# Three runs of matrix products whose first two weight blocks are loaded in the block before

**Profiler page.** How to read it: one execution, slowest core, us unless ns; L and a number is a source line. 1 busy time by engine, 2 the same in 40 slices (tenths; PEclk the granted TensorE clock), 3 DMA queues, 4 the chain that set the end, 5 groups by cost and what they waited for, 6 DMA issues and landing times. The chain is left out here.

```text
span 3201.4 us, 40245 instructions
## 1 busy us (share of the span) xinstructions
PE 2800.8 (87%) x17297; PEld 2187.0 (68%) x17297; DVE 1592.0 (50%) x2116; ACT 872.6 (27%) x1114; POOL 402.0 (13%) x376
## 2 busy tenths in 40 slices
PE   7999997788587669999998979589999659889997
PEld 5888874777462458788886863368888436668886
DVE  5555455666744453465545225654264536353342
ACT  3222244111234112322213233332222333332221
POOL 1111001111001210021100001212030100021110
PEclk9999998999797789999998987789999779989999
DMA  5554520000120012355553310123244200222331
GB/s 161 162 161 158 174 89 21 3 3 3 35 73 20 0 60 92 99 158 165 158 165 124 104 31 2 53 66 112 92 138 132 59 30 2 92 66 92 96 102 53
DMA packets 267299, 272.78 MB, mean 85 GB/s; under 512 B 10559, under 2 KB 248102, under 8 KB 266927
## 3 DMA queue, kind: packets, MB, share of 16 engines
q1 hardware_dynamic: 251760, 208.32, 21.3%
q0 software_dynamic: 15360, 61.87, 5.8%
HBM read 268.07 MB, written 2.10 MB: 84 GB/s over the span
## 5 line engine op out<-in xcount | busy, mean ns | idle before, releaser
L851 DVE TENSOR_TENSOR mlp_wl<-mlp_raw,mlp_wh 128x2048 fp32r<-128x2048 f32 x74 | 190.0, 2567 | 280.4 <-ACT mlp_wh L745 280.4
L851 DVE TENSOR_TENSOR mix_wl<-mix_raw,mix_wh 128x2048 fp32r<-128x2048 f32 (+2 forms) x66 | 153.2, 2321 | 236.2 <-ACT mix_wh L745 236.1
L665 PE MATMUL mix_ps<-h_mix_hi,mix_wh 128*128 128x512 f32 x624 | 245.2, 393 | 9.0 <-ACT mix_wh L745 9.0
L667 PE MATMUL mix_ps<-h_mix_lo,mix_wh 128*128 128x512 f32 x624 | 243.7, 391 | 0.0
L745 ACT ACTIVATE mix_wh<-mix_raw 128x2048 fp32r<-128x2048 f32 (+2 forms) x66 | 117.6, 1781 | 236.0 <-PE mix_ps L671 162.1
L745 ACT ACTIVATE mlp_wh<-mlp_raw 128x2048 fp32r<-128x2048 f32 x74 | 140.5, 1899 | 144.0 <-PE mlp_ps L671 88.8
L665 PE MATMUL ffn_ps<-h_rw_hi,ffn_wh 128*128 128x512 f32 x448 | 175.3, 391 | 0.0
L667 PE MATMUL ffn_ps<-h_rw_lo,ffn_wh 128*128 128x512 f32 x448 | 174.3, 389 | 0.0
L671 PE MATMUL mix_ps<-h_mix_hi,mix_wl 128*128 128x512 f32 x624 | 154.2, 389 | 0.0
L665 PE MATMUL mlp_ps<-view,mlp_wh 128*128 128x512 f32 x384 | 150.1, 391 | 0.0
L667 PE MATMUL mlp_ps<-view,mlp_wh 128*128 128x512 f32 x384 | 149.5, 389 | 0.0
(11 more groups left out here) (566 smaller groups left out, 6065.4 us busy)
## 6 DMA issues: line engine op xcount, KB each, us to landing
mlp_raw<-in_mlp_w SPq DMA_DIRECT2D x64, 1024.0 KB, 5.3
ffn_sraw<-in_ada_w POOLq DMA_DIRECT2D x34, 768.0 KB, 5.2
ffn_raw<-in_ffn_w_gu SPq DMA_DIRECT2D x44, 512.0 KB, 5.1
mix_raw<-in_ffn_w_gu SPq DMA_DIRECT2D x44, 512.0 KB, 4.6
mix_sraw<-in_ada_w POOLq DMA_DIRECT2D x22, 768.0 KB, 5.2
mix_raw<-in_a_w_in SPq DMA_DIRECT2D x12, 1024.0 KB, 5.3
mix_sraw<-in_kv_ada_w POOLq DMA_DIRECT2D x12, 768.0 KB, 5.0
ffn_raw<-in_w_in SPq DMA_DIRECT2D x8, 1024.0 KB, 5.2
```

Source lines behind the costliest of these rows:

```text
L665: nc.tensor.matmul(ps[:, it.banks[t], :], w(h, k, t), xh[:, k, :], start=it.first and k == it.k0, stop=False)
L667: nc.tensor.matmul(ps[:, it.banks[t], :], w(h, k, t), xl[:, k, :], start=False, stop=False)
L851: nc.vector.tensor_tensor(slot(wl, it), slot(raw, it), slot(wh, it).bitcast(F32), ALU.subtract)\
```

**Starting point.**

| what | value |
|---|---|
| time before, median of 3 | 3196.14 us (3194.76 to 3200.9) |
| profiled execution, its own time | 3203.16 us |
| its span | 3201.4 us |
| mean granted TensorE clock | 0.923 |
| TensorE busy (matmul) | 2800.8 us, 87% |
| VectorE busy | 1592.0 us, 50% |
| ScalarE busy | 872.6 us, 27% |
| weights of `mlp0` and `mlp1`: item of 1024 KB, median from issue to landing | 5.3 us |

**Computes.**

```python
# first block: x -> x + 0.5*swiglu; then
u_hy, u_rw, g_hy, g_rw = jnp.split(h @ w_in, split_at, axis=-1)
y_hy = _hyena_branch(u_hy, ...)
y_rw = _rwkv7_branch(u_rw, ...)          # ends in a group norm
merged = sigmoid(g_hy) * y_hy + sigmoid(g_rw) * y_rw
x = x + merged @ w_out
x = x + 0.5 * _swiglu(_rmsnorm(x, ffn2_norm), ffn2_w_gu, ffn2_w_down)
# second block, layer 0: mLSTM heads, then (hh * sigmoid(og)) @ w_out, then
y = jnp.square(jax.nn.relu(h @ w1)) @ w2
# second block, layer 1: causal attention o, then o @ w_out, then the same kind of MLP
```

**Modification.** The ring of each of the three runs is now allocated before the block that stands ahead of it, and the loads of items 0 and 1 are issued by SyncE in that block: in the RWKV group norm for `hy_in`, in the mLSTM heads for `mlp0`, in the attention for `mlp1`. That block waits on SyncE for both loads before it ends. The run then begins its own loads with item 2, and ScalarE does not wait for items 0 and 1. Between the mLSTM heads and `mlp0` stands one more block, the head norm and gate, which is unchanged. The group norm is called from the Hyena branch, after the ring of `hy_in` is allocated; the order of the blocks is the same. The input parts of `mlp0` now lie in the memory named `h_mix` and no longer in `h_ml`.

```diff
--- before.py
+++ after.py
@@
...
-def lay_out(steps):
+def lay_out(steps, ahead=0):
...
@@
...
                     it.fresh = gi == 0 and st.parts is not None
-                    loads[it.n % 2] += 32 if pair else 16
-                    it.loaded = loads[it.n % 2]
+                    if it.n >= ahead:
+                        loads[it.n % 2] += 32 if pair else 16
+                    it.loaded = loads[it.n % 2] if it.n >= ahead else None
                     it.earlier = [user.get(b) for b in banks]
...
@@
...
-def dense_buffers(nc, stack, tag):
+def ring_memory(nc, stack, tag):
+    return stack.enter_context(nc.sbuf_tensor(f"{tag}_raw", [P, 2, 2 * DT * P], F32))
+def ring_place(raw, it):
+    return raw[:, it.n % 2, 0:(it.k1 - it.k0) * it.wide].rearrange("p (k n) -> p k n", n=it.wide)
+def weights_of(it):
+    st, ks = it.gemm, slice(it.k0, it.k1)
+    at = it.gi * L if st.kind == "tokens" else it.js[0] * P
+    return st.w.rearrange("(k p) n -> p k n", p=P)[:, ks, at:at + it.wide]
+class Ahead:
+    def __init__(self, steps, raw, n=2):
+        self.items, self.raw, self.n = lay_out(steps, n), raw, n
+    def load(self, sp, arrived):
+        for it in self.items[:self.n]:
+            sp.dma_start(ring_place(self.raw, it), weights_of(it)).then_inc(arrived, 16)
+    def arrive(self, sp, arrived):
+        sp.wait_ge(arrived, 16 * self.n)
+def dense_buffers(nc, stack, tag, raw=None):
     b = Kept()
-    b.raw = stack.enter_context(nc.sbuf_tensor(f"{tag}_raw", [P, 2, 2 * DT * P], F32))
+    b.raw = ring_memory(nc, stack, tag) if raw is None else raw
     b.wh, b.wl = (stack.enter_context(nc.sbuf_tensor(f"{tag}_{n}", [P, 2, 2 * DT * P], F32R)) for n in ("wh", "wl"))
...
@@
-def dense(nc, e, tag, steps, buf):
-    items = lay_out(steps)
+def dense(nc, e, tag, steps, buf, ahead=None):
+    items = ahead.items if ahead else lay_out(steps)
+    begun = ahead.n if ahead else 0
     gemms = [st for st in steps if isinstance(st, Gemm)]
...
@@
...
         def _(sp):
-            for it in items:
+            for it in items[begun:]:
                 st = it.gemm
...
@@
...
                 else:
-                    at = it.gi * L if st.kind == "tokens" else it.js[0] * P
-                    sp.dma_start(slot(raw, it), st.w.rearrange("(k p) n -> p k n", p=P)
-                                 [:, ks, at:at + it.wide]).then_inc(loaded[it.n % 2], 16)
+                    sp.dma_start(slot(raw, it), weights_of(it)).then_inc(loaded[it.n % 2], 16)
         @block.tensor
...
@@
...
             def upper(it):
-                act.wait_ge(loaded[it.n % 2], it.loaded)
+                if it.loaded is not None:
+                    act.wait_ge(loaded[it.n % 2], it.loaded)
                 if it.n >= 2:
...
@@
...
-def hyena_branch(nc, e, I, h, buf, z2):
+def hyena_branch(nc, e, I, h, buf, z2, previous):
     uc, u = floats(e, 24, 12), floats(e, 8, 12)
...
@@
...
     with ExitStack() as s:
-        dense(nc, e, "hy_in", steps, buf(s, "hy_in"))
+        ahead = Ahead(steps, ring_memory(nc, s, "hy_in"))
+        previous(ahead)
+        dense(nc, e, "hy_in", steps, buf(s, "hy_in", ahead.raw), ahead=ahead)
     with ExitStack() as s:
...
@@
...
-def rwkv_group_norm(nc, e, y, bonus, g):
+def rwkv_group_norm(nc, e, y, bonus, g, ahead):
     with ExitStack() as s:
...
         m_done, cen_ready, sq_ready, v_done = sem("m_done"), sem("cen"), sem("sq"), sem("v_done")
-        inv_ready, rs_ready, steps = sem("inv"), sem("rs_ready"), sem("steps")
+        inv_ready, rs_ready, steps, arrived = sem("inv"), sem("rs_ready"), sem("steps"), sem("arrived")
         block = s.enter_context(nc.Block())
+        @block.sync
+        def _(sp):
+            ahead.load(sp, arrived)
+            ahead.arrive(sp, arrived)
         @block.tensor
...
@@
...
     rwkv_scan(nc, e, I, rkv, lw, a, kk, y)
-    rwkv_group_norm(nc, e, y, bonus, g)
+    return bonus, g
...
@@
...
-def mlstm_heads(nc, e, I, qk, v, rows, ccol, out, inv):
+def mlstm_heads(nc, e, I, qk, v, rows, ccol, out, inv, ahead):
@@
...
                                                        sem("out_done"), sem("steps"))
-        squared, mean_done = sem("squared"), sem("mean_done")
+        squared, mean_done, arrived = sem("squared"), sem("mean_done"), sem("arrived")
         block = s.enter_context(nc.Block())
...
@@
...
             sp.dma_start(causal[:, :], I["c_causal"]).then_inc(loaded, 16)
+            ahead.load(sp, arrived)
+            ahead.arrive(sp, arrived)
         @block.tensor
...
@@
...
-def mla_attention(nc, e, I, qn, qr, kn, kr, v, out):
+def mla_attention(nc, e, I, qn, qr, kn, kr, v, out, ahead):
     H = B_HEADS
...
@@
...
         p_normed, turned, pT_ready, used = sem("p_normed"), sem("turned"), sem("pT_ready"), sem("used")
-        out_done, steps = sem("out_done"), sem("steps")
+        out_done, steps, arrived = sem("out_done"), sem("steps"), sem("arrived")
         block = s.enter_context(nc.Block())
...
@@
...
             sp.dma_start(mask[:, :], I["c_causal_row"]).then_inc(loaded, 16)
+            ahead.load(sp, arrived)
+            ahead.arrive(sp, arrived)
         @block.tensor
...
@@
...
                     cosr, sinr, qn, qr)
-    mla_attention(nc, e, I, qn, qr, kn, kr, v, y)
+    return lambda ahead: mla_attention(nc, e, I, qn, qr, kn, kr, v, y, ahead)
...
@@
...
         x = e.x[:, :, :]
-        buf = lambda stack, tag: dense_buffers(nc, stack, tag)
+        buf = lambda stack, tag, raw=None: dense_buffers(nc, stack, tag, raw)
         ff, t = [tiles_of(e, 0, D_FF // P), tiles_of(e, D_FF // P, D_FF // P)], floats(e, 0, DT)
...
@@
...
                 dense(nc, e, "ffn1", steps + [mix, rw_in], buf(s3, "ffn1"))
-        rwkv_branch(nc, e, I, rkv, yw)
+        bonus, g = rwkv_branch(nc, e, I, rkv, yw)
         w = I["a_w_in_2"][0]
...
@@
...
             h = two_parts(nc, s2, "h_mix", DT)
-            hyena_branch(nc, e, I, h, buf, z2)
+            hyena_branch(nc, e, I, h, buf, z2, lambda ahead: rwkv_group_norm(nc, e, yw, bonus, g, ahead))
             gates = I["w_in"][:, N_HY + N_RW:N_HY + N_RW + 2 * D]
...
@@
...
             inv = floats(e, 0, H)
-            mlstm_heads(nc, e, I, qk, v, rows, ccol, y, inv)
-            head_norm_gate(nc, e, y, inv, og)
-        with ExitStack() as s2:
-            h = two_parts(nc, s2, "h_ml", DT)
             cut_h = Cut(y, H, h)
...
@@
...
             q_a = Gemm(I["b_w_q_a_2"][0], DT, h, Q_LORA // P, "copy", dst=cq, parts=norm)
-            dense(nc, e, "mlp0", [cut_h, ml_out] + mlp + [norm, q_a], buf(s2, "mlp0"))
-        mla_mixer(nc, e, I, cosr, sinr, cq, y)
+            steps = [cut_h, ml_out] + mlp + [norm, q_a]
+            with ExitStack() as s3:
+                ahead = Ahead(steps, ring_memory(nc, s3, "mlp0"))
+                mlstm_heads(nc, e, I, qk, v, rows, ccol, y, inv, ahead)
+                head_norm_gate(nc, e, y, inv, og)
+                dense(nc, e, "mlp0", steps, buf(s3, "mlp0", ahead.raw), ahead=ahead)
+        attention = mla_mixer(nc, e, I, cosr, sinr, cq, y)
         with ExitStack() as s2:
...
             mlp, _ = mlp_steps(e, I, 1, y, h, mla_out)
-            dense(nc, e, "mlp1", [cut_h, mla_out] + mlp, buf(s2, "mlp1"))
+            steps = [cut_h, mla_out] + mlp
+            ahead = Ahead(steps, ring_memory(nc, s2, "mlp1"))
+            attention(ahead)
+            dense(nc, e, "mlp1", steps, buf(s2, "mlp1", ahead.raw), ahead=ahead)
         store_output(nc, e, out)
```

**Effect.** New time over old: 0.9979, so close to no change.

| | kernel before | changed kernel |
|---|---|---|
| median | 3200.9 us (3194.16 to 3208.25, 22 runs) | 3191.77 us (3190.5 to 3197.91, 22 runs) |
| span of the profiled execution | 3201.4 us | 3193.7 us |
| mean granted TensorE clock | 0.923 | 0.925 |
| TensorE busy (matmul) | 2800.8 us | 2809.6 us |

The ratio of the changed kernel to the one before is 0.9979, 95% interval [0.9972, 0.9986]: a gain of 0.21%, 6.7 us of 3200 (4.5 to 9.0). The medians differ by 9.1 us and the ratio, which compares the means of the same executions, by 6.7, because each kernel's times fall into two groups, with medians of 3196.1 (7 executions) and 3201.4 (15) before and of 3191.3 (12) and 3196.0 (10) after; lower against lower the gain is 4.8 us, upper against upper 5.4.

The account below looks back on a forecast made before the run. TensorE was taken as busy for most of the span but idle at three run starts; 6.5 + 5.3 + 1.8 = 13.6 us, less about 1, gave 3196.1 - 12.6 = 3183.5 us, 8 times in 10 between 3178 and 3191.

Parts of the forecast that it names:

- three gains: Starts of the second block's first MLP run, second MLP run and Hyena run: 6.5, 5.3 and 1.8 us less.
- the sum: Whole kernel: 13.6 us gained at the three starts, less about 1 us, so 3196.1 - 12.6 = 3183.5 us.
- each start waits for its first weight item (item 0), and for nothing else: Three run starts: with item 0 already in the ring, ScalarE, input parts and products move earlier by 6.5, 5.3, 1.8 us.
- the blocks that carry the loads do not become longer: Blocks ahead of the runs: longer than a load, reading no weights meanwhile, so their end does not move.
- nothing is gained or lost behind the start: Rest of each run: item 1 not waited for, item 2 still issued after the first low part; no gain or loss.
- The cost of starting up: Start of each run: a few tenths may return, now hidden by the DMA wait; about 1 us taken off in all.
- The route to slower: Run starts: eight more 16-product groups at the slow pace, 8 x 2.5 = 20 us back, 3203 us; slower had chance 0.04.

**Why the prediction was right in its three gains and wrong in the sum.**

**The main cause.** The change gained 6.7 us (ratio 0.9979) where 12.6 were forecast, because allocating the weight ring of the first MLP run early moved that run's weight buffers by 4224 bytes per partition against the inputs that they are multiplied with. Its wide matmuls (128x128 by 128x512) then started 0.232 us apart and no longer 0.227, and that run, from its first matmul to the first of the block behind, took 491.0 us and not 483.1: 7.9 us of what the early load had won were lost again. At the worst point, near the end of the run, it was 8.8 us. The move alone, in the kernel before with nothing loaded ahead, made the run 7.8 us longer (483.1 to 490.9 us) and the kernel 0.3% slower (ratio 1.003, interval [1.0018, 1.0043]). The early load without the move, with the two small mLSTM tensors put elsewhere, left the run at 483.1 us, and the kernel was 0.36% faster (0.9964, interval [0.995, 0.9978]), 11.5 us, which agrees with the 12.6 forecast.

**That each start waits for its first weight item (item 0), and for nothing else: right.** After the change ScalarE began on item 0 of the first MLP run 0.3 us after the last work of the block ahead, where it had waited 6.5 us from the issue of the DMA, and in the second run 0.28 us after the engines met, where it had waited 5.3. In the Hyena run the 1.85 us wait was gone, and from the first matmul of the group norm to the first of the run took 34.8 us and not 36.8. The input parts and products moved along, as said.

**That the blocks that carry the loads do not become longer: right.** The loads landed within them; SyncE's own wait for both was about 8 us, each time long before the other engines were through.

**That nothing is gained or lost behind the start: wrong.** This is the step that failed: the prediction put this term at nothing, and it was 7.9 us. It looked at order and waits alone. The prediction read the diff as one that moves two DMAs; it also moves memory, as the ring is now allocated while the mLSTM's rows and columns are live. That it is memory that counts, and which, was shown by moves of 128 bytes: with only the low parts of the weights moved, the products of the low parts took 0.2324 us each and those of the high parts 0.2271 to 0.2273 in the same execution; with weights and one input moved together, that input's products stayed at 0.2267 to 0.2270 and those of the input that had stayed behind took 0.2331. So it is the distance between the weights and the moving input. Before the change all these distances are multiples of 512 bytes. Distances changed by 256 or 512 bytes were fast (0.2271 and 0.2276), by 32, 64, 128, 320, 384 or 544 slow (0.2324 to 0.2334), and by 192 in between (0.2300).

The Trainium skill, "TensorE: Matmul & The Clock Gate", section "Step-by-step: what each phase is for", says that weights and the streaming input are read through two ports and that "Loading the next tile's weights doesn't steal SBUF read bandwidth from the running matmul." In this case the place of one against the other is worth 5 to 6 ns of each matmul of 512 columns, so the measurement limits that sentence. That the two reads get into each other's way is a reading that would fit, but no run here shows it; why the distance counts stays open.

**The cost of starting up: seen, but not kept.** About 1 us was set aside. In the second MLP run the first 16 matmuls, at a granted clock of 0.50 around them, took 6.72 us instead of 5.77; that run made the loss good later and took 437.5 us to the first matmul of the block behind, against 437.7 before. In the first MLP run the first 16 took 6.18 us against 6.31.

**The route to slower: did not happen.** It was that TensorE would stay at the slow pace of its first matmuls, 2.5 us per 16. After the first 16 of the first MLP run the next 16 took 3.89 us; the low clock did not last. The loss was of another kind: 0.09 us per 16 matmuls, but in all the wide ones of that run.

**What the two spans hide.** They differ by 7.7 us, close to the measured gain, but not by the three gains and the loss alone. The recurrent scan, which the change does not touch, took 279.7 us in the trace of before and 283.9 after, and the Hyena branch, with its run, 295.9 and 287.9, at other stretches of low clock (TensorE granted 1.2 GHz, not 2.4): the mean granted clock of the scan was 0.95 and 0.92, that of the Hyena branch 0.80 and 0.83. In five further traces whose scan and Hyena code is that of the kernel before, the scan took 280.3 to 284.0 us and the Hyena branch 285.8 to 289.2, so those differences belong to the executions and not to the change. The waits that went away (6.5, 5.3 and 1.85 us) less the 7.9 us lost make 5.8 us, inside the measured gain's interval (4.5 to 9.0 us); the rest is smaller than this scatter and is not assigned to anything.

**What to carry to other kernels.**

A diff that moves an allocation has to be read as a memory map too: write down the addresses of both operands of the hot matmuls before and after, and compare their distance. Where it changes by anything but a multiple of 256 bytes (as far as tried here), measure. Here all distances of the fast kernel were multiples of 512 bytes, and another home for two small tensors gave the 8 us back; an unused tensor that restores the distance would be another way, not tried in the changed kernel. And when a gain is smaller than the waits that demonstrably went away, line up the same instructions of both traces and look where the lead shrinks: steadily over a run means the pitch, in one step means a wait.

**What the runs showed of the hardware that was not expected.**

- The time from one 128x128 by 128x512 matmul to the next depends on the byte distance between its weights and its moving input in SBUF: 0.227 to 0.228 us with the distance unchanged (a multiple of 512 bytes) or changed by 256 or 512 bytes, 0.232 to 0.233 us with six others, 0.230 with 192. The weight loads themselves kept their 188 ns (188 to 189 in the largest groups of the changed kernel).
- A stage without any change in its code varied by 6.6 us (the scan, 277.4 to 284.0) to 10 us (the Hyena branch in the kernels whose code for it is that of before, 285.8 to 295.9) between executions, with the stretches in which TensorE was granted its lower clock.
